# A hybrid decoder layer: the input projection on rows that are not normed, with 1/rms applied to its results

## The chip, the cores and the metric

The kernel is one program on one core of a Trainium2 chip. The core has five engines that run their own instruction streams and meet at semaphores: TensorE (PE; its weight loads are listed as PEld), VectorE (DVE), ScalarE (ACT), GpSimd (POOL) and SyncE (SP). Sixteen DMA engines move data between the chip's memory and the core's on-chip memory (SBUF). Matrix products land in PSUM, eight banks of 128 partitions by 2 KB. The metric is the device time of one launch in microseconds (us), lower is better.

## The reference

One decoder layer over 256 tokens of width 2048, all in float32. What matters here, in the reference's own terms:

```python
h = rmsnorm(x, norm1_g[l])                       # x * rsqrt(mean(x*x) + EPS) * g
(c_a, c_g, g_q, g_k, g_v, g_g, g_low, f_q, f_k, f_v, f_f) = jnp.split(h @ w_in[l], split_points, axis=-1)
y_conv = conv_mixer(c_a, c_g, ...)               # a * sigmoid(gate), causal conv of 31 taps, layer norm, silu
y_gla = gla_mixer(g_q, g_k, g_v, g_g, g_low, ...)  # gated linear attention, 4 heads, chunks of 64
y_fox = fox_mixer(f_q, f_k, f_v, f_f, ...)       # attention with a forget gate, 4 heads
x = x + concatenate([y_conv, y_gla, y_fox]) @ w_out[l]
x = x + hier_moe(rmsnorm(x, norm2_g[l]), ...)    # 4 groups of 8 experts, 2 experts for a token
return rmsnorm(x, final_norm_g)
```

The factor 1/rms belongs to a row (a token), so (x / rms * g) @ w_in equals ((x * g) @ w_in) / rms, row by row.

## The kernel before

The program is written out by hand: each engine's stream is a Python function, and the order of the lines is the order of execution. There is no scheduler. The stages are the input projection, the three mixers, the output projection, the router, and a loop over blocks of tokens for the experts.

**Getting x into shape.** SyncE loads x in two halves of 128 tokens into `y` (semaphores `x_in[0]`, `x_in[1]`), then halves of 512-column slices of `w_in` into the three buffers of `wbuf` (2.10 MB each, `w_full`). ScalarE squares each half of x and sums (L537), VectorE makes the mean (L792), ScalarE the root (L541), VectorE the reciprocal `r1` and the scaled rows in `mixT` (L795, L796). TensorE turns these rows, 32 transposes of 128 by 128 into eight PSUM banks (L1226), and VectorE evicts them, times the norm's weight g, to `hT` (L802). `ident` is the identity matrix that transposes need; GpSimd makes it among its other constants.

**Products in parts.** float32 data are split into a part that fits the type float32r and a rest. ScalarE copies `hT` to `x_hi` (L567), VectorE subtracts to make `x_lo` (L811). For a weight half j, `split_hi(j)` on ScalarE (L572) and `split_lo(j)` on VectorE (L818) do the same into `w_split`. A tile is then three passes: high weights by high x, high weights by low x, low weights by high x. `x_hi` lies in the same memory as `y`, so it may only be written once all of x has been turned.

**The transposed projection.** Six slices of `w_in` (conv inputs, gates, queries, keys) are computed with the weights as the stationary operand, so that columns end on partitions and tokens along the free axis. That is a loop of two iterations of three slices m, each slice in two halves of 8 k-steps, each half in four column chunks c (`tile`, L1232 to L1252, matmuls at L1246). The first half of all, j = 0, is not split: it uses `wbuf` and `hT` as they are, in full float32. Each matmul in float32 shows as two instructions. Results gather in banks 4 to 7; ScalarE copies them to `projT` (L587), the fourth chunk's copy after one more `split_hi`. TensorE's next slice waits for these copies (`proj_read`, L1238), and at the turn of the loop for all of the first iteration (L1240). The stream ends near 177 us.

**Behind it.** TensorE turns the parameter rows that came in by DMA (it waits for twelve transfers, `params_in`, L1307), multiplies the narrow `w_small` (L1314), and goes on with `tokens()` (L1296): the rest of `w_in`, now with x as the stationary operand and tokens on partitions, in between the mixers' own small products. ScalarE reads those results (`read_proj`, L600). GpSimd waits for `x_lo_moved` (L503) and builds `bias_k` and `bias_q`, which VectorE completes (from L867) for the forgetting attention's scores.

**Parameters.** Nineteen small transfers, among them `w_small` and the router's weights with rows of 16, 32 and 64 bytes, are issued from ScalarE's queue (L544 to L560), between the two roots (L541) and the copies to `x_hi` (L567).

Of the kernel before, what the change touches and what calls it, by code (L numbers as in the profile page):

```python
# [28 lines left out]
ALU = mybir.AluOpType  # L29
# [3 lines left out]
P = 128  # L33
EPS = 1e-6
# [3 lines left out]
def hybrid_layer(nc, x, norm1_g, w_in, conv_w, conv_b, conv_ln_g, conv_ln_b, gla_w2, gla_b2, gla_norm_g,  # L38
# [47 lines left out]
    with ExitStack() as ctx:  # L86
# [36 lines left out]
        eps = sb("eps", [P, 1])  # L123
        convbT, lngT, lnbT, b2T = (vecT[:, CC * n:CC * (n + 1)] for n in range(4))
# [96 lines left out]
        xs_made = sem("xs_made")  # L221
# [250 lines left out]
        def _(pool):  # L472
# [3 lines left out]
            def step(ins):  # L476
# [4 lines left out]
            nc.gpsimd.memset(ident[:, :], 0.0)  # L481
# [9 lines left out]
            nc.gpsimd.affine_select(out=ident[:, :], in_=ident[:, :], compare_op=ALU.not_equal, fill=1.0,  # L491
                                    base=0, pattern=[[-1, P]], channel_multiplier=1).then_inc(consts_made, 1)
# [8 lines left out]
            nc.gpsimd.tensor_copy(count[:, :], count_i).then_inc(consts_made, 1)  # L501

# [18 lines left out]
        def _(act):  # L521

            def row(ap):
                return ap.rearrange("a (r p) -> (a r) p", p=P)

# [19 lines left out]
            act.dma_start(w_small[:, :, 32:32 + RANK], small[:, :, O_LOW:O_LOW + RANK]).then_inc(params_in, 16)  # L545
            act.dma_start(w2[32:32 + RANK, :], gla_w2[0]).then_inc(params_in, 16)  # L546
            act.dma_start(fox_bias[:, :], fox_f_b.rearrange("a h -> h a")).then_inc(params_in, 16)
            r0 = 0
            for v in (conv_b, conv_ln_g, conv_ln_b, gla_b2, gla_norm_g, norm2_g):
                n = v.shape[1] // P  # L550
                act.dma_start(vec_rows[r0:r0 + n, :], row(v)).then_inc(params_in, 16)
                r0 += n
            act.dma_start(tap_rows, conv_w[0].rearrange("k (r p) -> (k r) p", p=P)).then_inc(params_in, 16)
            act.dma_start(g2T[:, :], norm2_g[0].rearrange("(p k) -> p k", k=KD)).then_inc(params_in, 16)
            act.dma_start(wr[:, :, 0:NG], router_group_w[0].rearrange("(k p) g -> p k g", p=P)).then_inc(router_in, 16)
            for g in range(NG):
                act.dma_start(wr[:, :, NG + EPG * g:NG + EPG * (g + 1)],
                              router_expert_w[0, g].rearrange("(k p) e -> p k e", p=P)).then_inc(router_in, 16)
            act.dma_start(br[:, 0:NG], router_group_b.partition_broadcast(P).rearrange("p a g -> p (a g)")).then_inc(router_in, 16)
            act.dma_start(br[:, NG:NG + NE], router_expert_b.rearrange("a g e -> a (g e)").partition_broadcast(P)  # L560
                          .rearrange("p a g -> p (a g)")).then_inc(router_in, 16)
# [217 lines left out]
        def _(dve):  # L779
# [41 lines left out]
            for j in range(1, T_HALVES + 1):  # L821
                split_lo(j)
# [849 lines left out]
```

## Time and profile before

| | us |
|---|---|
| median of 3 runs | 1365.37 |
| lowest, highest | 1364.4, 1368.15 |
| the profiled execution, its own time | 1364.35 |
| its span | 1362.6 |

| engine | busy us | share of the span |
|---|---|---|
| TensorE | 1156.8 | 85% |
| TensorE weight loads | 655.1 | 48% |
| VectorE | 520.6 | 38% |
| ScalarE | 278.2 | 20% |
| GpSimd | 11.4 | 1% |

The profile is one execution; its trace begins at 0 and covers the span. Busy shares are averages over stages with different limits: in the first 50 us TensorE has long gaps, up to about 350 us it is nearly always busy, and in the expert loop after 470 us the DMA engines move about 425 GB/s. In the trace's rows, a time in square brackets is how long the engine had been idle before, and after the arrow what released it. Rows with SPq, ACTq or POOLq are instructions of an engine's own queue, such as the issue of a transfer; an issue can take long. The granted clock of TensorE has two levels, 2.4 GHz (1.00) and 1.2 GHz (0.50); a number in between is a mean over the window.

### The profile page before, as it was taken

To read this page: it belongs to the slowest core of one execution; us is meant where nothing else is said; L and a number is where in the kernel's file an instruction comes from. 1 tells how busy PE (TensorE), PEld (TensorE's weight loads), DVE (VectorE), ACT (ScalarE), POOL (GpSimd) and SP (SyncE) were. 2 spreads that over 40 slices of the span, in tenths; PEclk is the share of its full clock that TensorE was granted. 3 is DMA by queue.
4 is the path that set the end of the run, shared out by engine and by line. 5 is a ranking of instruction groups with operands and counts; after the bars stand their busy time and mean duration, and the time that the engine had idled before them with its cause. 6 is when DMAs were issued, how large, how long until landed. Compare 5 with 4: busy or idle time off the path is not lost.

```text
span 1362.6 us, 21364 instructions
## 1 busy us (share of the span) xinstructions
PE 1156.8 (85%) x8070; PEld 655.1 (48%) x8071; DVE 520.6 (38%) x902; ACT 278.2 (20%) x379; POOL 11.4 (1%) x32
## 2 busy tenths in 40 slices
PE   5799999999999887777779899878787777879886
PEld 4699978876467533333333333433333333333432
DVE  2533359993333343222332412423332222332423
ACT  2433366323331210001011111001100001111012
POOL 1000010000000000000000000000000000000000
PEclk9899999999999899989999999989899898999999
DMA  8454543556138399999999998999999999999993
GB/s 257 131 186 169 179 146 124 186 194 238 62 124 335 135 427 425 428 424 425 429 426 428 426 424 352 404 426 429 426 426 428 424 426 425 428 429 424 429 423 148
DMA packets 81380, 448.71 MB, mean 329 GB/s; under 512 B 18590, under 2 KB 18748, under 8 KB 49996
## 3 DMA queue, kind: packets, MB, share of 16 engines
q1 hardware_dynamic: 65952, 446.71, 80.0%
q10 hardware_dynamic: 15404, 1.66, 0.9%
q8 instruction: 18, 0.29, 0.1%
q14 instruction: 6, 0.05, 0.0%
HBM read 446.25 MB, written 2.10 MB: 329 GB/s over the span
## 4 chain that ended last, share of the span: by engine, by line
PE 53%; DMA 35%; DVE 4%; ACT 3%; issue 3%; ACTq 2%; SPq 1%; DVEq 0%
DMA wbuf<-in_ffn_w_up 34%; PE bank L1561 16%; PE bank L1246 9%; PE bank L1593 5%; PE bank L1296 5%; PE bank L1328 4%; PE bank L1581 4%; PE bank L1348 3%; PE bank L1536 2%; DVE w_split L818 1%; PE bank L1548 1%; ACT w_split L572 1%; ACTq L546 1%; SPq L413 1%; PE bank L1487 1%
## 5 line engine op out<-in xcount | busy, mean ns | idle before, releaser
L1561 PE MATMUL bank<-wbuf,arena 128*32 128x256 f32 (+1 forms) x3520 | 285.9, 447 | 116.8 <-DMA wbuf<-in_ffn_w_up 71.4
L1561 PEld LDWEIGHTS bank<-wbuf,arena 128*32 128x32 f32 (+1 forms) x3520 | 137.1, 125 | 273.3 <-issue 146.3
L1593 PE MATMUL bank<-arena 128*128 128x512 f32 x480 | 213.2, 597 | 26.6 <-ACT arena L739 26.6
L1201 DVE TENSOR_TENSOR y<-bank,y 128x512 f32<-128x512 f32 x240 | 166.0, 692 | 136.1 <-PE bank L1593 136.1
L1155 DVE TENSOR_TENSOR arena<-bank,arena 128x128 f32<-128x128 f32 (+1 forms) x30 | 9.4, 314 | 419.8 <-ACT arena L734 419.8
L1593 PEld LDWEIGHTS bank<-arena 128*128 128x128 f32 x480 | 88.9, 190 | 153.1 <-issue 153.1
L729 ACT ACTIVATE arena<-bank 128x256 f32<-128x256 f32 (+1 forms) x30 | 12.6, 419 | 570.3 <-PE bank L1561 570.3
L1581 PE MATMUL bank<-wbuf,arena 128*32 128x512 f32 (+1 forms) x960 | 126.9, 596 | 1.6 <-DMA wbuf<-in_ffn_w_down 1.6
L818 DVE TENSOR_TENSOR w_split<-wbuf,w_split 128x4096 fp32r<-128x4096 f32 x21 | 92.8, 4423 | 73.0 <-ACT w_split L572 72.9
L1246 PE MATMUL bank<-x_hi,w_split 128*128 128x256 f32 x704 | 93.1, 285 | 10.9 <-ACT w_split L572 8.6
L1246 PEld LDWEIGHTS bank<-x_hi,w_split 128*128 128x128 f32 x704 | 88.5, 194 | 11.7 <-ACT w_split L572 9.0
L572 ACT ACTIVATE w_split<-wbuf 128x4096 fp32r<-128x4096 f32 x21 | 75.9, 3621 | 64.9 <-DMA wbuf<-in_w_in 64.9
L1296 PE MATMUL bank<-w_split,x_hi 128*128 128x512 f32 x320 | 77.1, 393 | 0.0
L1581 PEld LDWEIGHTS bank<-wbuf,arena 128*32 128x32 f32 (+1 forms) x960 | 34.2, 114 | 73.1 <-issue 65.8
L1536 PE MATMUL bank<-mixT,arena 128*32 128x512 f32 (+1 forms) x496 | 67.7, 594 | 0.0
L1296 PEld LDWEIGHTS bank<-w_split,x_hi 128*128 128x128 f32 x320 | 59.4, 188 | 13.4 <-issue 1.1
L1328 PE MATMUL bank<-wbuf,mixT 128*128 128x512 f32 x128 | 55.5, 593 | 1.6 <-ACT mixT L673 1.6
L1161 DVE COPY arena<-bank 32x256 f32<-32x256 f32 (+1 forms) x110 | 45.7, 415 | 24.2 <-PE bank L1644 23.1
L739 ACT ACTIVATE arena<-bank 128x512 f32<-128x512 f32 x35 | 20.4, 596 | 160.7 <-PE bank L1581 160.7
L1246 PE MATMUL bank<-x_lo_first,w_split 128*128 128x256 f32 x352 | 50.0, 285 | 0.0
L846 DVE SCALAR_TENSOR_TENSOR arena<-arena,tapT 128x255 f32<-128x255 f32 (+29 forms) x120 | 46.3, 469 | 0.0
L1246 PEld LDWEIGHTS bank<-x_lo_first,w_split 128*128 128x128 f32 x352 | 46.0, 195 | 0.0
(293 smaller groups left out, 810.5 us busy)
## 6 DMA issues: line engine op xcount, KB each, us to landing
wbuf<-in_ffn_w_gate SPq DMA_DIRECT2D x60, 2048.0 KB, 18.2
wbuf<-in_ffn_w_up SPq DMA_DIRECT2D x60, 2048.0 KB, 22.7
wbuf<-in_ffn_w_down SPq DMA_DIRECT2D x60, 2048.0 KB, 22.0
wbuf<-in_w_in SPq DMA_DIRECT2D x22, 2048.0 KB, 7.7
wbuf<-in_w_out SPq DMA_DIRECT2D x8, 2048.0 KB, 8.2
y<-in_x SPq DMA_DIRECT2D x4, 1024.0 KB, 8.6
result<-y SPq DMA_DIRECT2D x4, 512.0 KB, 2.8
arena<-in_final_norm_g ACTq DMA_DIRECT2D x1, 1024.0 KB, 7.3
```

Of the source, the lines that this page charges most:

```text
L572: nc.scalar.activation(w_split[:, j % 3, 1, :], wbuf[:, j % 3, 0, :], ACT.Copy).then_inc(w_hi_made, 1)
L818: V.tensor_tensor(w_split[:, j % 3, 0, :], wbuf[:, j % 3, 0, :], w_split[:, j % 3, 1, :].bitcast(F32), ALU.subtract).then_inc(w_lo_made, 1)
L846: V.scalar_tensor_tensor(conv_y[:, a + s:b], conv_u[:, a:b - s], w, conv_y[:, a + s:b], ALU.mult, ALU.add).then_inc(tap, 1)
L1161: ins = V.tensor_copy(selwT[S][S * j:S * (j + 1), j, :], bank[0][0:S, 0:T])
L1201: V.tensor_tensor(cols, bank[1 + s % 3][:, :], cols, ALU.add).then_inc(y_added, 1)
L1246: ins = mm(dst, w_part[:, b, w_half, at_k:at_k + P], x_part[:, 8 * half + k, :], start=(half == 0 and p == 0 and k == 0), stop=(half == 1 ...
L1296: ins = mm(bank[n % 3][:, :], x_part[:, 8 * half + k, t * P:(t + 1) * P], w_split[:, j % 3, w_half, k * COLS:(k + 1) * COLS], start=(half ...
L1328: ins = mm(bank[(34 + n) % 3][:, :], mixT[:, k, t * P:(t + 1) * P], wbuf[:, b, k // 8, k % 8 * COLS:(k % 8 + 1) * COLS], start=(first and ...
L1536: ins = mm(bank[7 * g][S * j:S * (j + 1), :], sel[:, t, 0:S], h2[:, t, g, j], start=(t == 0), stop=(t == TT - 1), skip_group_check=True)
L1561: ins = mm(bank[4][S * j:S * (j + 1), 0:width], xTe[:, kk * S:(kk + 1) * S], wbuf[:, b, j // (J // 2), a:a + width], start=(kk == 0), stop ...
L1581: ins = mm(bank[6 + g][S * j:S * (j + 1), :], hTe[:, q * S:(q + 1) * S], wbuf[:, 2, q // 2, a:a + COLS], start=(q == 0), stop=(q == QF - 1 ...
L1593: mm(bank[1 + s % 3][:, :], selwT[S][:, c // groups, t * P:(t + 1) * P], o_sb[:, c % groups * COLS:(c % groups + 1) * COLS], start=True, s ...
```

## The change

Rows are no longer normed ahead of the projection. TensorE turns the raw rows of `y` as soon as each half of x has landed, after eight matmuls on the identity. `hT` then holds x times g. The mean, root and reciprocal (`r1`) are made beside that. After the unsplit half tile TensorE multiplies `r1`, spread over 128 columns, by the identity, which puts 1/rms of token t into column t of bank 3 on all partitions; VectorE copies it to `r_spread`. VectorE, no longer ScalarE, reads the transposed results and multiplies by `r_spread`; ScalarE's reads of the other results take `r1` as their scale, since there tokens lie on partitions. The nineteen parameter transfers are issued from GpSimd, ahead of its wait for `x_lo_moved`. `ident` is GpSimd's first constant.

The diff, cut to what is spoken of:

```diff
+        r_spread = sb("r_spread", [P, T])
...
-        xs_made = sem("xs_made")
+        r_made = sem("r_made")
+        r_turned = sem("r_turned")
+        r_copied = sem("r_copied")
...
-            nc.gpsimd.memset(ident[:, :], 0.0)
+            step(nc.gpsimd.memset(ident[:, :], 0.0))
+            nc.gpsimd.affine_select(out=ident[:, :], in_=ident[:, :], compare_op=ALU.not_equal, fill=1.0,
...
+            small = w_in[0].rearrange("(p k) c -> p k c", k=KD)
+            pool.dma_start(w_small[:, :, 0:FH], small[:, :, O_FF:O_FF + FH]).then_inc(params_in, 16)
+            pool.dma_start(w_small[:, :, 32:32 + RANK], small[:, :, O_LOW:O_LOW + RANK]).then_inc(params_in, 16)
+            pool.dma_start(w2[32:32 + RANK, :], gla_w2[0]).then_inc(params_in, 16)
+            pool.dma_start(fox_bias[:, :], fox_f_b.rearrange("a h -> h a")).then_inc(params_in, 16)
...
+            for v in (conv_b, conv_ln_g, conv_ln_b, gla_b2, gla_norm_g, norm2_g):
+                n = v.shape[1] // P
+                pool.dma_start(vec_rows[r0:r0 + n, :], row(v)).then_inc(params_in, 16)
+                r0 += n
+            pool.dma_start(tap_rows, conv_w[0].rearrange("k (r p) -> (k r) p", p=P)).then_inc(params_in, 16)
+            pool.dma_start(g2T[:, :], norm2_g[0].rearrange("(p k) -> p k", k=KD)).then_inc(params_in, 16)
...
+            for g in range(NG):
+                pool.dma_start(wr[:, :, NG + EPG * g:NG + EPG * (g + 1)],
+                              router_expert_w[0, g].rearrange("(k p) e -> p k e", p=P)).then_inc(router_in, 16)
...
             pool.wait_ge(x_lo_moved, 1)
             nc.gpsimd.memset(bias_k[:, :, :].bitcast(F32), 0.0)
...
-            for t in range(TT):
-                act.wait_ge(mean1, t + 1)
-                nc.scalar.activation(rt1[:, t:t + 1], ms1[:, t:t + 1], ACT.Sqrt).then_inc(root1, 1)
-
-            small = w_in[0].rearrange("(p k) c -> p k c", k=KD)
-            act.dma_start(w_small[:, :, 0:FH], small[:, :, O_FF:O_FF + FH]).then_inc(params_in, 16)
...
             act.wait_ge(xs_turned, 2 * KD // 4)
+            act.wait_ge(sumsq1, TT)
             for g in range(4):
                 act.wait_ge(xT_made, 5 + g)
                 nc.scalar.activation(x_hi[:, 4 * g:4 * g + 4, :], hT[:, 4 * g:4 * g + 4, :], ACT.Copy).then_inc(x_hi_made, 1)
+            act.wait_ge(mean1, 1)
+            nc.scalar.activation(rt1, ms1, ACT.Sqrt).then_inc(root1, 1)
 
             def split_hi(j):
 
@@ -573,19 +575,8 @@
                                      ACT.Copy).then_inc(w_hi_made, 1)
 
 
-            split_hi(1)
-            for m in range(T_HALVES // 2):
-                split_hi(2 * m + 2)
-                for c in range(CC):
-                    if c == CC - 1:
-                        split_hi(2 * m + 3)
-                        act.wait_ge(w_free[(2 * m + 1) % 3], (2 * m + 1) // 3 + 1)
-                    else:
-                        act.wait_ge(proj_done, m * (CC - 1) + c + 1)
-
-                    at_t = (m % 3 * 2 + m // 3) * CC + c
-                    nc.scalar.activation(projT[:, at_t * T:(at_t + 1) * T], bank[4 + c][:, 0:T],
-                                         ACT.Copy).then_inc(proj_read, 1)
+            for j in range(1, T_HALVES + 2):
+                split_hi(j)
...
-                nc.scalar.activation(dst, bank[n % 3][:, :], func).then_inc(proj_read, 1)
-
+                nc.scalar.activation(dst, bank[n % 3][:, :], func, scale=r1[:, n % TT:n % TT + 1]).then_inc(proj_read, 1)
+
+            act.wait_ge(r_made, 1)
             act.wait_ge(small_done, 1)
             nc.scalar.activation(x_lo[1][:, :, :], x_lo[0][:, :, :].bitcast(F32), ACT.Copy).then_inc(x_lo_moved, 1)
+            act.wait_ge(proj_read, 6 * CC)
             nc.scalar.activation(conv_y, conv_y, ACT.Sigmoid).then_inc(sig_made, 1)
...
-            for t in range(TT):
-                dve.wait_ge(sumsq1, t + 1)
-                V.tensor_scalar(ms1[:, t:t + 1], ss1[:, t:t + 1], 1.0 / D, EPS, ALU.mult, ALU.add).then_inc(mean1, 1)
-            for t in range(TT):
-                dve.wait_ge(root1, t + 1)
-                link(V.reciprocal(r1[:, t:t + 1], rt1[:, t:t + 1]))
-                V.tensor_scalar(mixT[:, 8 * t:8 * t + 8, :].rearrange("p a b -> p (a b)"), y[:, t, :],
-                                r1[:, t:t + 1], None, ALU.mult).then_inc(xs_made, 1)
             dve.wait_ge(g1_in, 16)
...
+            dve.wait_ge(sumsq1, TT)
+            V.tensor_scalar(ms1, ss1, 1.0 / D, EPS, ALU.mult, ALU.add).then_inc(mean1, 1)
...
+            dve.wait_ge(root1, 1)
+            V.reciprocal(r1, rt1).then_inc(r_made, 1)
...
-            for j in range(1, T_HALVES + 1):
-                split_lo(j)
+            split_lo(1)
+            dve.wait_ge(r_turned, 1)
+            V.tensor_copy(r_spread[:, :], bank[3][:, 0:T]).then_inc(r_copied, 1)
+            for m in range(T_HALVES // 2):
+                split_lo(2 * m + 2)
+                if m == 0:
+                    dve.wait_ge(r_copied, 1)
+                for c in range(CC):
+                    if c == CC - 1:
+                        dve.wait_ge(w_free[(2 * m + 1) % 3], (2 * m + 1) // 3 + 1)
+                    else:
+                        dve.wait_ge(proj_done, m * (CC - 1) + c + 1)
+
+                    at_t = (m % 3 * 2 + m // 3) * CC + c
+                    V.tensor_tensor(projT[:, at_t * T:(at_t + 1) * T], bank[4 + c][:, 0:T], r_spread[:, :],
+                                    ALU.mult).then_inc(proj_read, 1)
+                if 2 * m + 3 <= T_HALVES:
+                    split_lo(2 * m + 3)
             dve.wait_ge(rows_turned, 1)
             V.tensor_copy(vecT[:, :], bank[3][:, 0:NVEC])
             V.tensor_copy(tapT[:, :], bank[3][:, P:P + TAPS * CC]).then_inc(vecs_made, 1)
 
             dve.wait_ge(small_done, 1)
-            V.tensor_copy(lowT[32:32 + RANK, :], bank[3][32:32 + RANK, 0:T])
-            link(V.tensor_scalar(ftmp[0:FH, T:2 * T], bank[3][0:FH, 0:T], fox_bias[:, 0:1], None, ALU.add))
+            V.tensor_tensor(lowT[32:32 + RANK, :], bank[3][32:32 + RANK, 0:T], r_spread[32:32 + RANK, :], ALU.mult)
+            link(V.tensor_tensor(ftmp[0:FH, T:2 * T], bank[3][0:FH, 0:T], r_spread[0:FH, :], ALU.mult))
+            link(V.tensor_scalar(ftmp[0:FH, T:2 * T], ftmp[0:FH, T:2 * T], fox_bias[:, 0:1], None, ALU.add))
             V.scalar_tensor_tensor(ftmp[0:FH, 0:T], ftmp[0:FH, T:2 * T], -1.0, ftmp[0:FH, T:2 * T], ALU.mult, ALU.min).then_inc(f_abs, 1)
             V.tensor_scalar(ftmp[0:FH, T:2 * T], ftmp[0:FH, T:2 * T], 0.0, None, ALU.min).then_inc(small_read, 1)
             split_lo(13)
...
+            def keep_warm(n):
+
+                for _ in range(n):
+                    mm(bank[6][:, 0:P], ident[:, :], ident[:, :], start=True, stop=True)
+
             pe.wait_ge(consts_made, 1)
-            xs = mixT[:, :, :].rearrange("p a b -> p (a b)").rearrange("p (t d k) -> p t d k", t=TT, k=KD)
+            keep_warm(8)
+            xs = y[:, :, :].rearrange("p t (d k) -> p t d k", k=KD)
             for n in range(2 * KD // 4):
                 t = n // 4
                 if n % 4 == 0:
-                    pe.wait_ge(xs_made, t + 1)
+                    pe.wait_ge(x_in[t], 16)
                 for i in range(4):
                     ins = nc.tensor.transpose(bank[n][:, i * P:(i + 1) * P], xs[:, t, :, n % 4 * 4 + i], ident[:, :])
                 ins.then_inc(xs_turned, 1)
...
+                                pe.wait_ge(r_made, 1)
+                                for t in range(TT):
+                                    ins = mm(bank[3][:, t * P:(t + 1) * P], r1[:, t:t + 1].to_broadcast([P, P]),
+                                             ident[:, :], start=True, stop=True)
+                                ins.then_inc(r_turned, 1)
```

ScalarE's stream from the transfers to the first reads of results (`x_hi` is made at L567 in both kernels; `w_split` are the high parts of weight halves). Before:

```order
L554 DMA g2T<-in_norm_g 128x16
L555 DMA wr<-in_router_group_w 128x16x4
L557 DMA wr<-in_router_expert_w 128x16x8 x4
L559 DMA br<-in_router_group_b 128x4
L560 DMA br<-in_router_expert_b 128x32
L567 ACTIVATE x_hi<-hT 128x1024 x4
L572 ACTIVATE w_split<-wbuf 128x4096 x2
L587 ACTIVATE arena<-bank 128x256 x3
```

Now:

```order
L550 DMA g1T<-in_norm_g 128x16
L561 ACT_TABLE_LOAD
L561 ACTIVATE mixT,stat<-y 128x2048 x2
L567 ACTIVATE x_hi<-hT 128x1024 x4
L569 ACT_TABLE_LOAD
L569 ACTIVATE stat<-stat 128x2
L574 ACTIVATE w_split<-wbuf 128x4096 x13
L595 ACTIVATE x_lo_then<-x_lo_first 128x4096
```

No transfer stands between the squares and `x_hi`; the root comes behind `x_hi`, and thirteen high parts follow each other with no read between them.

VectorE's stream over the transposed projection (`arena` holds `projT`, and further down the small gate inputs). Before:

```order
L802 TENSOR_TENSOR hT<-bank,g1T 128x4x128 x8
L811 TENSOR_TENSOR x_lo_first<-hT,x_hi 128x1024 x4
L818 TENSOR_TENSOR w_split<-wbuf,w_split 128x4096 x12
L824 COPY vecT<-bank 128x34
L825 COPY tapT<-bank 128x124
L828 COPY arena<-bank 16x256
L829 TENSOR_SCALAR arena<-bank,fox_bias 4x256
```

Now:

```order
L787 TENSOR_TENSOR hT<-bank,g1T 128x4x128 x8
L793 TENSOR_SCALAR stat<-stat 128x2
L798 TENSOR_TENSOR x_lo_first<-hT,x_hi 128x1024 x4
L802 RECIPROCAL stat<-stat 128x2
L807 TENSOR_TENSOR w_split<-wbuf,w_split 128x4096
L812 COPY r_spread<-bank 128x256
L807 TENSOR_TENSOR w_split<-wbuf,w_split 128x4096
L824 TENSOR_TENSOR arena<-bank,r_spread 128x256 x4
L807 TENSOR_TENSOR w_split<-wbuf,w_split 128x4096 x2
```

The reads stand between the low parts, four after every second one; this pair of rows goes on to the end of the six slices.

## Rows read from the trace of the kernel before

**Rows 1.** The page: its span and its chain by engine and line.

```profile
span 1362.6 us, 21364 instructions
...
PE 53%; DMA 35%; DVE 4%; ACT 3%; issue 3%; ACTq 2%; SPq 1%; DVEq 0%
```

**Rows 2.** The chain of waits, first 300 us: start, length, what.

```profile
50.11 53.08 PE bank L1246 x440
...
107.42 69.37 PE bank L1246 x576
```

**Rows 3.** Timeline, 0 to 60 us: start, length, engine, line, operation, idle before.

```profile
4.12 0.39 POOL L501 CAST count<-arena 128x256 f32<-128x256 int32 x1
5.92 1.91 ACT L537 ACTIVATE mixT<-y 128x2048 f32<-128x2048 f32 x1 [3.39 <-DMA y<-in_x]
...
8.41 1.91 ACT L537 ACTIVATE mixT<-y 128x2048 f32<-128x2048 f32 x1 [0.49 <-DMA y<-in_x]
...
10.64 0.63 ACTq L544 DMA_DIRECT2D arena<-in_w_in  x1
...
13.60 5.86 PE L1226 MATMUL bank<-ident,mixT 128*128 128x128 f32 x32 [13.60 <-DVE mixT L796]
...
21.27 15.77 PE L1246 MATMUL bank<-hT,wbuf 128*128 128x256 f32 x64 [1.82 <-DVE hT L802]
...
37.47 0.62 ACTq L560 DMA_DIRECT2D br<-in_router_expert_b  x1
38.20 3.90 ACT L567 ACTIVATE x_hi<-hT 128x1024 fp32r<-128x1024 f32 x4 [26.17 <-issue]
...
45.65 2.07 PE L1246 MATMUL bank<-x_hi,w_split 128*128 128x256 f32 x8 [8.61 <-ACT w_split L572]
```

**Rows 4.** TensorE's waits, 60 to 180 us: total, times, longest.

```profile
PE bank L1246 <- ACT arena L587: 1.4, 1, 1.4
```

**Rows 5.** TensorE's timeline at L1515, 442 to 460 us.

```profile
443.27 5.18 PE L1515 MATMUL bank<-ident 128*128 128x128 f32 x44
```

**Rows 6.** Groups of instructions, 0 to 60 us: busy time, mean ns, idle before.

```profile
L572 ACT ACTIVATE w_split<-wbuf 128x4096 fp32r<-128x4096 f32 x3 | 10.7, 3604 | 0.0
...
L818 DVE TENSOR_TENSOR w_split<-wbuf,w_split 128x4096 fp32r<-128x4096 f32 x2 | 8.8, 4422 | 1.7 <-ACT w_split L572 1.7
...
L802 DVE TENSOR_TENSOR hT<-bank,g1T 128x512 f32<-128x512 f32 x8 | 5.3, 688 | 0.6 <-PE bank L1226 0.5
```

**Rows 7.** By window: last, the granted clock, the DMA share and GB/s.

```profile
2.00:8.40 6.40, 0.00 (x0) 0.00 (x0) 0.15 (x1) 2.53 (x3) 2.27 (x11) 1.00 0.91 362
8.40:11.30 2.90, 0.00 (x0) 0.00 (x0) 0.15 (x1) 2.87 (x3) 0.00 (x0) 1.00 1.05 399
16.00:24.00 8.00, 6.18 (x29) 5.43 (x28) 4.14 (x7) 0.00 (x0) 0.00 (x0) 0.84 1.11 351
```

**Rows 8.** The same by window for line L1246 alone: instructions of PE and PEld.

```profile
21.27:25.50 4.23, 4.23 (x12) 3.41 (x13) 0.60 1.16 315
25.50:37.04 11.54, 11.54 (x54) 9.83 (x52) 1.00 0.50 37
```

**Rows 9.** VectorE's timeline, 180 to 210 us.

```profile
185.29 0.47 DVE L829 TENSOR_SCALAR arena<-bank,fox_bias 4x256 f32<-4x256 f32 x1
...
190.90 1.31 DVE L851 TENSOR_TENSOR arena<-arena 128x1024 f32<-128x1024 f32 x1 [0.15 <-ACT arena L604]
...
203.31 0.28 DVE L867 CAST bias_q<-F_rows 4x256 fp32r<-4x256 f32 x1
```

**Rows 10.** TensorE's timeline, 237 to 238 us.

```profile
237.65 0.49 PE L1387 MATMUL bank<-arena 128*128 128x128 f32 x2 [0.21 <-DVE arena L924]
```

**Rows 11.** DMA queues, 0 to 60 us: packets, MB, share of 16 engines.

```profile
q10 hardware_dynamic: 15260, 0.61, 15.4%
```

**Rows 12.** GpSimd's timeline, 186 to 212 us.

```profile
188.55 0.95 POOL L504 MEMSET bias_k<- 128x1024 f32 x1 [184.04 <-ACT x_lo_then L603]
...
194.66 0.34 POOL L512 MEMSET bias_q<- 4x256 f32 x1
```

More of the change, by code:

```diff
@@ L479, in step @@
                 pool.wait_ge(pool_step, steps[0])
-            nc.gpsimd.memset(ident[:, :], 0.0)
+            step(nc.gpsimd.memset(ident[:, :], 0.0))
+            nc.gpsimd.affine_select(out=ident[:, :], in_=ident[:, :], compare_op=ALU.not_equal, fill=1.0,
+                                    base=0, pattern=[[-1, P]], channel_multiplier=1).then_inc(consts_made, 1)
             nc.gpsimd.memset(before[:, :], 1.0)
@@ L490, in _ @@
             step(nc.gpsimd.iota(count_i, pattern=[[1, T]], base=0, channel_multiplier=0))
-            nc.gpsimd.affine_select(out=ident[:, :], in_=ident[:, :], compare_op=ALU.not_equal, fill=1.0,
-                                    base=0, pattern=[[-1, P]], channel_multiplier=1).then_inc(consts_made, 1)
             nc.gpsimd.affine_select(out=before[:, :], in_=before[:, :], compare_op=ALU.is_gt, fill=0.0,
@@ L501, in _, with row @@
             nc.gpsimd.tensor_copy(count[:, :], count_i).then_inc(consts_made, 1)
+            def row(ap):
+                return ap.rearrange("a (r p) -> (a r) p", p=P)
+            small = w_in[0].rearrange("(p k) c -> p k c", k=KD)
[3 more added lines that the diff above has]
+            pool.dma_start(fox_bias[:, :], fox_f_b.rearrange("a h -> h a")).then_inc(params_in, 16)
+            r0 = 0
+            for v in (conv_b, conv_ln_g, conv_ln_b, gla_b2, gla_norm_g, norm2_g):
[4 more added lines that the diff above has]
+            pool.dma_start(g2T[:, :], norm2_g[0].rearrange("(p k) -> p k", k=KD)).then_inc(params_in, 16)
+            pool.dma_start(wr[:, :, 0:NG], router_group_w[0].rearrange("(k p) g -> p k g", p=P)).then_inc(router_in, 16)
+            for g in range(NG):
+                pool.dma_start(wr[:, :, NG + EPG * g:NG + EPG * (g + 1)],
+                              router_expert_w[0, g].rearrange("(k p) e -> p k e", p=P)).then_inc(router_in, 16)
+            pool.dma_start(br[:, 0:NG], router_group_b.partition_broadcast(P).rearrange("p a g -> p (a g)")).then_inc(router_in, 16)
+            pool.dma_start(br[:, NG:NG + NE], router_expert_b.rearrange("a g e -> a (g e)").partition_broadcast(P)
+                          .rearrange("p a g -> p (a g)")).then_inc(router_in, 16)
             pool.wait_ge(x_lo_moved, 1)
@@ L521, in _ @@
         def _(act):
-            def row(ap):
-                return ap.rearrange("a (r p) -> (a r) p", p=P)
             act.dma_start(g1T[:, :], norm1_g[0].rearrange("(p k) -> p k", k=KD)).then_inc(g1_in, 16)
@@ L538, in _ @@
                                      ACT.Square, accum_out=ss1[:, t:t + 1]).then_inc(sumsq1, 1)
-            for t in range(TT):
-                act.wait_ge(mean1, t + 1)
-                nc.scalar.activation(rt1[:, t:t + 1], ms1[:, t:t + 1], ACT.Sqrt).then_inc(root1, 1)
-            small = w_in[0].rearrange("(p k) c -> p k c", k=KD)
-            act.dma_start(w_small[:, :, 0:FH], small[:, :, O_FF:O_FF + FH]).then_inc(params_in, 16)
[L545 to L561, printed above, removed]
             act.wait_ge(xs_turned, 2 * KD // 4)
+            act.wait_ge(sumsq1, TT)
             for g in range(4):
@@ L1511, in _ @@
             ins.then_inc(logits_done, 1)
-            def keep_warm(n):
-                for _ in range(n):
-                    mm(bank[6][:, 0:P], ident[:, :], ident[:, :], start=True, stop=True)
             keep_warm(22)
```

## The prediction, made before the changed kernel ran

> **What bounds the kernel now.** I read the page first: its chain gives TensorE 53% and DMA 35% of 1362.6 us [rows 1]. The chain of waits shows that up to 176.8 us nearly all of it is line 1246, the transposed input projection: 440 instructions from 50.11 us, 576 from 107.42 us [rows 2]. Below 50 us TensorE is not the bound. The timeline tells why [rows 3]: ScalarE has squared both halves of x by 10.4 us, then stands in its own queue issuing 19 parameter transfers, from 10.64 (L544) to 38.09 us (end of L560), and only then makes x_hi (38.20). TensorE, with turned rows since 21.27 us, does the one half tile that needs no split (15.77 us, to 37.04), then idles 8.61 us until 45.65. Each later half runs three passes per column chunk: x_hi by w_hi, x_lo by w_hi, x_hi by w_lo; the third pass first starts at 50.11. Between 60 and 180 us TensorE waits 1.4 us for line 587, and for nothing else by a microsecond [rows 4]. So a microsecond won ahead of 50.11 should be won at the end, if weights, parameters and VectorE keep up.
>
> **The anchor.** I work out when that first third pass (50.11 before) starts, and carry the difference on.
>
> *x turned.* The halves of x are there at 5.92 and 8.41 us [rows 3]. The two squares of 1.91 us, the root, two reciprocals and the two scalings leave the path. GpSimd makes the identity ahead of its other constants, so it is there early; the 8 warming matmuls are 16 instructions, 1.9 us at L1515's 5.18/44 = 0.118 us [rows 5], or 3.9 at 0.246 (15.77/64, L1246), done before 5.92 either way. 32 transposes took 5.86 us, 0.183 each: the first 16 end at 8.85, the second at 11.8, and one eviction of 0.69 [rows 6] makes 12.5. At half clock I allow 13.4.
>
> *w_in's first half.* This comes later, so it is the new start. 2.32 MB had moved from 2 to 8.4 us, 1.16 MB more to 11.3 [rows 7]. x (2.10 MB) and this half (2.10 MB) need 4.19 MB: before, about 13.0 us plus 0.7 that x also took from last byte to its user, 13.7. Now small packets come in from about 5 us, as GpSimd's last constant ends at 4.51 [rows 3]. With small packets beside them the queues moved 351 GB/s instead of 399 [rows 7]; at that rate from 5.5 us on the half lands at 14.3. Bounds: 13.7 (no contention) to 15.7 (double the loss).
>
> *The unsplit half tile.* 15.77 us before, with the granted clock at a mean of 0.60 for its first 4.23 us and 1.00 after [rows 8]. All at 2.4 GHz it would be 15.77 − 4.23 × 0.40 = 14.1. TensorE is busier ahead of it now, but still idles some 2 us; I take 15.0, with 14.1 and 15.8 as ends. It ends at 29.3.
>
> *Its cover.* x_hi (4 copies, 3.90 us) ends near 17, the root and r1 follow within some 2 us. w_in's second half lands near 20.3 (another 2.10 MB at 351 GB/s); its high part takes 3.60 and its low part 4.42 us [rows 6], to 28.3. The third pass needs it at 31.7: hidden, with 3 us to spare. It becomes the bound if that half lands after 23.7.
>
> *New on TensorE.* Spreading r1 over a bank: two fp32 matmuls, four instructions of 0.118 us, 0.5 us; r1 is ready long before. No bound but 0.4 to 0.8. Then two passes of 8 instructions at 69.37/576 = 0.120 us, 1.9 us [rows 2].
>
> Sum: 14.3 + 15.0 + 0.5 + 1.9 = 31.7 us, against 50.11: 18.4 us earlier.
>
> **The projection loop.** ScalarE loses 24 copies out of PSUM, VectorE gets them as multiplications by r_spread. VectorE has two 4.42 us splits per two halves of 11.5 us (96 instructions of 0.120), so four reads of about 0.47 (L829, also out of PSUM [rows 9]) fit; nothing for them. At the loop's turn TensorE waited 1.4 us because ScalarE did a whole split before the fourth copy. VectorE now reads it at once, some 0.5 us: 0.9 gained, bounds 0.4 and 1.0.
>
> **Behind the loop.** Reads with a scale out of r1 replace unscaled ones in the same number: nothing, ±0.2. VectorE gets one more operation (fox logits times r_spread) before it splits a weight half: 0.5 us, of which the 0.15 us it waited before L851 is cover [rows 9]. Its chain runs without rest into L1387, where TensorE already waits 0.21 us [rows 10], so 0.35 us is lost; bounds 0 and 0.6. From there on all starts earlier by one amount, the experts' loads too.
>
> **Sum.** 18.4 + 0.9 − 0.35 = 18.95 us off the profiled execution's 1364.35 us: 1345.4. The median of the runs is 1365.37, 1.0 higher, so I predict **1346 us**. Ends of the terms: 13.7, 14.1 and 0.4 give 20.0 + 1.0, 1344.4; 15.7, 15.8 and 0.8 give 15.9 + 0.4 − 0.6 = 15.7, 1349.7.
>
> **Rivals.**
>
> *A, the queue moves the cost to the weights (12%).* The small packets took 15.4% of 60 us on all 16 engines, 9.2 us [rows 11]. If they all get in ahead of w_in's second half, that lands at about 18.9 + 9.2 = 28.1 instead of 20.3; splits to 36.1; the third pass starts there, 14.0 us earlier than before: 1350.8. Against it: with three weight halves moving, the 351 GB/s was all they took.
>
> *B, GpSimd is too slow at it (slower, 10%).* On ScalarE the issues took 27.45 us for some 15,100 packets, 1.8 ns each [rows 3, 11]. No row shows GpSimd issuing one. It must then build bias_k and bias_q, 6.45 us from 188.55 to 195.0 [rows 12], which VectorE takes at 203.31 [rows 9]; that moves to about 184, so GpSimd must be free by 178, 173 us after it starts: 11.5 ns a packet. Beyond that each microsecond is lost, and from 13 ns on the kernel is slower than before by over 0.3%; at 14 ns GpSimd ends near 216 and the time is about 1384. Against it: a factor of 6 over ScalarE's price.
> The Trainium skill speaks for this rival: "DMA: Bandwidth & Descriptors", section "SWDGE vs HWDGE vs iDMA", says that transfers issued from GpSimd have their descriptors computed by software on its cores, those issued from ScalarE by hardware. "SBUF — State Buffer", section "SBUF: two separate sides", adds that this software cannot write them while VectorE runs a copy in a two-port mode. No row of this trace shows either. What VectorE runs below 170 us after the change is nearly all subtractions and multiplications with two inputs, where the second rule names copies.
>
> *C, the early gain is larger (10%).* Warm clock throughout and weights undisturbed, as in the sum's lower end: 1342 to 1344.4.
>
> *D, nothing measurable (3%).* The gain is taken back by a wait in the loop that I don't see, say VectorE's reads held by a split whose weights are late: 1362 to 1368. Against: a buffer of w_in comes round after two halves, 23 us, and its chain is 6.0 + 0.7 for the load, 3.60 and 4.42 for the splits, 14.7.
>
> **Chances.** Forecast 65%, A 12, B 10, C 10, D 3. The range 1342 to 1352 takes in the forecast, A and C, which leaves B, D and some misses of size. No change can be told from one within 0.3%, about 4 us. Faster by over that 0.88 (the forecast, A, C and what B leaves below 12 ns), the same 0.03, slower 0.09.
>
> **What the changed trace would show.** TensorE's transposes starting near 6 us, the unsplit half near 14.3, and the 128×256 stream unbroken from there to about 158 us; x_hi near 13 on ScalarE, no issue rows between; r1's matmuls right behind the unsplit half with no wait; a wait of about 0.5 us at the loop's turn near 88 us; GpSimd's transfers over well before 170 us. The prediction is wrong if the unsplit half starts after 16 us, if TensorE waits for a split of w_in's second half, or if VectorE waits for bias_begun.

## The result, and the profile of the changed kernel

The changed kernel took 1353.2 us (median of 6 runs, 1352.23 to 1355.38), the kernel before 1369.28 us beside it (6 runs, 1364.4 to 1372.14): a ratio of 0.9882, 95% interval 0.9864 to 0.9901. So it is faster by about 1.2%, and 7 us slower than the 1346 us of the forecast, 1.2 us outside the range. The profiled execution took 1352.6 us (span 1350.6) against 1364.35 (1362.6) before, 11.75 us less where the sum had 18.95.

The page of the changed kernel: its span, its DMA queues, and its chain. A line of queues gives packets, MB and the share of 16 engines' time.

```profile
span 1350.6 us, 21402 instructions
...
q1 hardware_dynamic: 65952, 446.71, 80.9%
q0 software_dynamic: 720, 0.60, 0.3%
q10 hardware_dynamic: 288, 1.06, 0.2%
...
PE 55%; DMA 35%; DVE 4%; issue 3%; ACT 2%; SPq 1%; DVEq 0%; ACTq 0%
```

The small transfers now go through a queue called q0, in 720 packets, where ScalarE's queue q10 had carried the same transfers in one packet for each piece of 16 to 512 bytes (15,260 packets in the first 60 us, [rows 11]). TensorE's part of the chain went from 53 to 55%.

The timeline of the changed kernel, 0 to 60 us (start, length, engine, line, operation, idle before and what ended it):

```profile
4.62 1.31 POOL L511 DMA_DIRECT2D arena<-in_w_in  x1
...
5.96 5.59 PE L1238 MATMUL bank<-ident,y 128*128 128x128 f32 x32 [0.62 <-DMA y<-in_x]
...
11.60 3.90 ACT L567 ACTIVATE x_hi<-hT 128x1024 fp32r<-128x1024 f32 x4 [1.08 <-DVE hT L787]
...
17.11 15.50 PE L1258 MATMUL bank<-hT,wbuf 128*128 128x256 f32 x64 [5.55 <-DMA wbuf<-in_w_in]
...
18.48 0.56 POOL L527 DMA_DIRECT2D br<-in_router_expert_b  x1
30.32 3.62 ACT L574 ACTIVATE w_split<-wbuf 128x4096 fp32r<-128x4096 f32 x1 [13.31 <-DMA wbuf<-in_w_in]
...
32.44 0.61 PE L1284 MATMUL bank<-ident,stat 128*128 128x128 f32 x4
33.97 4.42 DVE L807 TENSOR_TENSOR w_split<-wbuf,w_split 128x4096 fp32r<-128x4096 f32 x1 [16.40 <-ACT w_split L574]
...
33.99 1.22 PE L1258 MATMUL bank<-x_hi,w_split 128*128 128x256 f32 x8 [0.94 <-ACT w_split L574]
...
38.45 2.18 PE L1258 MATMUL bank<-x_hi,w_split 128*128 128x256 f32 x16 [2.29 <-DVE w_split L807]
```

Read against [rows 3]: TensorE turns x from 5.96 us instead of 13.60, ScalarE makes x_hi at 11.60 instead of 38.20, GpSimd is done with its issues at 19.04. Those steps came out as forecast. But the unsplit half tile starts at 17.11 us, after TensorE has waited 5.55 us for w_in's first half, and ScalarE gets w_in's second half only at 30.32, after 13.31 us of waiting for its transfer. Its high part ends at 33.94, its low part at 38.4, and there the first third pass starts: 38.45 us, where I had 31.7 and the kernel before 50.11. That is 6.75 of the 7.2 us by which this execution missed its sum. Two of the signs that the prediction had named for being wrong are there: the unsplit half starts after 16 us, and TensorE waits for a split of w_in's second half.

TensorE's waits up to 400 us in the changed kernel (total, times, longest), with the one that answers to [rows 4]:

```profile
PE bank L1258 <- DMA wbuf<-in_w_in: 5.5, 1, 5.5
PE bank L1258 <- DVE w_split L807: 2.3, 1, 2.3
...
PE bank L1258 <- DVE arena L824: 0.5, 1, 0.5
...
PE bank L1405 <- DVE arena L930: 0.2, 1, 0.2
```

The wait at the loop's turn is 0.5 us now. Before, it was 1.4 for line 587 [rows 4]; the 0.2 us ahead of L1405 are those of [rows 10].

### The profile page after: what moved, and what is told of

Same layout as the page of the kernel before. It is cut to its first block, busy times and chain, and to the rows that moved or that the text cites. A ratio compares the mean times of both kernels' runs of the same rounds, so it can differ in the third digit from the quotient of the medians.

```text
span 1350.6 us, 21402 instructions
## 1 busy us (share of the span) xinstructions
PE 1161.1 (86%) x8090; PEld 657.5 (49%) x8091; DVE 527.1 (39%) x924; ACT 271.4 (20%) x354; POOL 26.4 (2%) x51
## 4 chain that ended last, share of the span: by engine, by line
PE 55%; DMA 35%; DVE 4%; issue 3%; ACT 2%; SPq 1%; DVEq 0%; ACTq 0%
DMA wbuf<-in_ffn_w_up 33%; PE bank L1574 16%; PE bank L1258 9%; PE bank L1606 6%; PE bank L1314 5%; PE bank L1594 4%; PE bank L1346 4%; PE bank L1366 3%; PE bank L1549 2%; DMA wbuf<-in_w_in 2%; DVE w_split L807 1%; PE bank L1561 1%; SPq L417 1%; ACT arena L716 1%; PE bank L1505 1%
```

## Where the weights were held up

Windows of both kernels, the granted clock, the DMA share and GB/s at the end of each line. The changed kernel first:

```profile
10.50:14.00 3.50, 1.06 (x10) 0.87 (x8) 3.50 (x6) 2.42 (x4) 3.50 (x6) 1.00 0.99 197
...
18.00:20.50 2.50, 2.50 (x8) 2.00 (x8) 0.00 (x0) 0.00 (x0) 1.04 (x2) 0.60 1.12 106
20.50:24.00 3.50, 3.50 (x18) 3.09 (x17) 0.00 (x0) 0.00 (x0) 0.00 (x0) 1.00 1.12 115
```

The kernel before:

```profile
10.50:14.00 3.50, 0.40 (x2) 0.43 (x3) 2.07 (x5) 1.51 (x3) 0.00 (x0) 1.00 1.06 388
18.00:20.50 2.50, 1.46 (x13) 1.26 (x11) 2.36 (x4) 0.00 (x0) 0.00 (x0) 1.00 1.11 352
20.50:24.00 3.50, 2.73 (x7) 2.17 (x8) 0.12 (x1) 0.00 (x0) 0.00 (x0) 0.63 1.10 350
```

In both the DMA engines are busy throughout (share about 1.0 or above), but in the changed kernel they moved 197, 106 and 115 GB/s where they had moved 388, 352 and 350. The two dips follow GpSimd's two groups of issues with many pieces: the narrow columns of w_in (4,096 pieces of 16 and 64 bytes, issued 4.62 to 7.07) and the router's weights (10,240 pieces of 16 and 32 bytes, 12.20 to 17.95). The packets tell how. The DMA queues of the changed kernel, 18 to 24.5 us:

```profile
q1 hardware_dynamic: 211, 0.43, 82.1%
q0 software_dynamic: 198, 0.26, 25.9%
```

and of the kernel before, 19 to 25 us:

```profile
q1 hardware_dynamic: 998, 2.01, 94.8%
q10 hardware_dynamic: 1389, 0.03, 16.0%
```

In both, a packet of weights (q1) and a packet of small pieces come about in turn, 211 to 198 and 998 to 1,389. ScalarE's queue put one piece into a packet, so by these counts a packet of weights waited for one or two pieces. GpSimd's queue put many into one: 14,898 pieces in 720 packets, 21 on average. In its window above, 198 packets carried 0.26 MB, which at 32 bytes a piece is an estimated 41 pieces each. The counts agree with what the Trainium skill says ("DMA: Bandwidth & Descriptors", section "SWDGE vs HWDGE vs iDMA"): packets of up to 64 descriptors, and an engine that changes queues only between packets.

How many pieces got in beside the weights differs too: 1,389 in 6 us on ScalarE's queue, some 8,100 in 6.5 us on GpSimd's (198 times 41). ScalarE's queue was not slow in itself. The queues of the kernel before, 34 to 37 us, with no weights moving:

```profile
q10 hardware_dynamic: 5245, 0.17, 94.7%
```

These are some 1,750 pieces a microsecond, against 230 beside the weights. That turns between packets are the cause of the lower rate rests on these counts, and no run separates fuller packets from an earlier issue. What the runs below do show is that the small pieces cost the time.

## Experiments

Two theories and their rivals are named in the expectations, P against Q on the weights, S against R on which part of the change gives the gain. The kernel before ran beside each.

### GpSimd's transfers wait for w_in's second half

```diff
+            pool.wait_ge(w_full[1][0], 16)
             pool.dma_start(w_small[:, :, 0:FH], small[:, :, O_FF:O_FF + FH]).then_inc(params_in, 16)
```

> GpSimd waits until w_in's second half has landed before it issues any parameter transfer. Theory P (the transfers of small pieces hold the DMA engines while x and w_in's first two halves come in, and so set the first third pass at 38.45 us): the unsplit half starts at about 13.8 us instead of 17.11, the second half lands near 19 instead of 30.32, the first third pass starts near 31.5, and the time is 6 to 7.5 us below the changed kernel. Rival Q (the weights are late for another reason, such as TensorE and ScalarE reading early, or transfers on SP's own queue): both landings stay within 1 us of 17.11 and 30.32 and the time stays within 1.5 us of the changed kernel.

Measured: 1344.51 us (1343.67 to 1344.67), ratio to the kernel before 0.9819 (0.9792 to 0.9847), 8.7 us below the changed kernel. Its timeline:

```profile
13.90 14.08 PE L1259 MATMUL bank<-hT,wbuf 128*128 128x256 f32 x64 [2.07 <-DMA wbuf<-in_w_in]
...
20.56 3.62 ACT L575 ACTIVATE w_split<-wbuf 128x4096 fp32r<-128x4096 f32 x1 [3.29 <-DMA wbuf<-in_w_in]
20.83 1.31 POOL L512 DMA_DIRECT2D arena<-in_w_in  x1 [16.16 <-DMA wbuf<-in_w_in]
...
30.18 2.08 PE L1259 MATMUL bank<-x_hi,w_split 128*128 128x256 f32 x16
```

The first half lands at 13.9, the second at 20.56, the first third pass starts at 30.18. Q falls, and P's mechanism holds, with 8.7 us where it asked for 6 to 7.5; 1.4 of them are the unsplit half, 14.08 us long here instead of 15.50 (below). A second set of runs of this kernel, further down, gives 6.9 us. One wait makes this the faster version: it beats both kernels.

### Only the router's transfers wait

```diff
+            pool.wait_ge(w_full[1][0], 16)
             pool.dma_start(wr[:, :, 0:NG], router_group_w[0].rearrange("(k p) g -> p k g", p=P)).then_inc(router_in, 16)
```

> Only the seven router transfers wait for w_in's second half; the twelve others go out as in the changed kernel. Theory P: the unsplit half still starts near 17.1 us, the second half lands near 22 us, the first third pass starts behind the unsplit half at about 17.1 + 15.5 + 0.6 + 1.9 = 35.1 us, so 3 to 3.5 us below the changed kernel. Rival Q: no change.

Measured: 1349.3 us, ratio 0.9858 (0.9829 to 0.9886), 3.9 below the changed kernel.

```profile
17.14 15.63 PE L1259 MATMUL bank<-hT,wbuf 128*128 128x256 f32 x64 [5.41 <-DMA wbuf<-in_w_in]
...
23.73 3.62 ACT L575 ACTIVATE w_split<-wbuf 128x4096 fp32r<-128x4096 f32 x1 [6.55 <-DMA wbuf<-in_w_in]
...
34.96 2.08 PE L1259 MATMUL bank<-x_hi,w_split 128*128 128x256 f32 x16
```

The unsplit half starts at 17.14 as in the changed kernel, so the twelve early transfers hold the first half by 3.2 us (17.14 against 13.90). The second half lands at 23.73 instead of 30.32, so the seven router transfers hold it by 6.6 us. Three doses of pieces, none, 4,402 and 14,898, and landings of the second half at 20.56, 23.73 and 30.32: 9.76 us over 14,898 pieces is 10.5 ns of one engine's time for a piece (9.76 × 16 / 14,898), and 11.5 for the first 4,402. For ScalarE's queue there is a number by another measure, the time its packets took: 15.4% of 60 us for 15,260 packets [rows 11], 9.7 ns each. The two are near each other, but that a piece costs the same on either queue is not shown. By the share GpSimd's 720 packets took 7.0% of the first 60 us in the changed kernel and 12.5% in this run, 4.5 and 8.1 ns a piece for the same pieces, so a share depends on what runs beside it.

### Only the parameter transfers moved, and only the rows changed

The two parts of the change apart. First the kernel before with its transfers issued from GpSimd, at the place where the changed kernel has them:

```diff
-            act.dma_start(w_small[:, :, 0:FH], small[:, :, O_FF:O_FF + FH]).then_inc(params_in, 16)
...
+            pool.dma_start(w_small[:, :, 0:FH], small[:, :, O_FF:O_FF + FH]).then_inc(params_in, 16)
```

> The kernel before with one part of the change: the parameter transfers issued from GpSimd; rows are still normed ahead of turning. Theory S (nearly all the gain comes from freeing ScalarE's queue): x_hi starts near 21.5 us instead of 38.2, the second half of w_in lands near 30 and sets the first third pass at 38.5 to 39.5, the loop's turn still costs 1.4 us, so the time is 0.5 to 2 us above the changed kernel. Rival R (the gain comes from turning raw rows): the time stays within 4 us of the kernel before.

Then the changed kernel with its transfers on ScalarE's queue:

```diff
-            pool.dma_start(w_small[:, :, 0:FH], small[:, :, O_FF:O_FF + FH]).then_inc(params_in, 16)
...
+            act.dma_start(w_small[:, :, 0:FH], small[:, :, O_FF:O_FF + FH]).then_inc(params_in, 16)
...
             act.wait_ge(xs_turned, 2 * KD // 4)
...
+            pe.wait_ge(consts_made, 2)
```

The last line, and the same one in the kernel with the transfers on SP below, makes TensorE wait for GpSimd's constants (done by 4.7 us) ahead of the matmuls on the narrow columns, since the transfers no longer stand behind them.

> The changed kernel with its parameter transfers back on ScalarE's queue, between the squares and x_hi. Theory S: ScalarE reaches x_hi at about 38 us, the root with its table load comes behind it, so the first third pass starts near 51.5 us, and 0.9 us comes back at the loop's turn: within 2 us of the kernel before. Rival R: at least 8 us below the kernel before.

Measured: 1353.41 us for the first (ratio 0.9881, 0.9851 to 0.9911), the time of the full change; 1371.24 us for the second (ratio 1.0014, 0.9998 to 1.0029), the time of the kernel before. The first is 0.2 us above the full change by the medians and 0.95 by the profiled executions, where theory S had 0.5 to 2. The timeline of the first:

```profile
19.34 3.90 ACT L566 ACTIVATE x_hi<-hT 128x1024 fp32r<-128x1024 f32 x4 [7.30 <-PE bank L1225]
...
21.12 14.08 PE L1245 MATMUL bank<-hT,wbuf 128*128 128x256 f32 x64 [1.82 <-DVE hT L801]
30.43 3.62 ACT L571 ACTIVATE w_split<-wbuf 128x4096 fp32r<-128x4096 f32 x1 [7.19 <-DMA wbuf<-in_w_in]
...
38.56 2.18 PE L1245 MATMUL bank<-x_hi,w_split 128*128 128x256 f32 x16 [1.45 <-DVE w_split L817]
```

It turns x 7.6 us later than the changed kernel and starts the unsplit half 4.0 us later, and yet its first third pass starts at 38.56, 0.11 us later: both wait for the second half of w_in, at 30.43 and 30.32. (x_hi starts at 19.34 us here, 2 us earlier than expected, which changes nothing for that reason.) The timeline of the second, with raw rows:

```profile
14.08 15.77 PE L1258 MATMUL bank<-hT,wbuf 128*128 128x256 f32 x64 [1.95 <-DMA wbuf<-in_w_in]
...
30.96 10.18 ACTq L557 DMA_DIRECT2D wr<-in_router_expert_w  x4
...
42.96 3.90 ACT L567 ACTIVATE x_hi<-hT 128x1024 fp32r<-128x1024 f32 x4 [32.43 <-issue]
...
48.81 1.23 PE L1284 MATMUL bank<-ident,stat 128*128 128x128 f32 x4 [18.97 <-DVE stat L802]
...
56.39 2.17 PE L1258 MATMUL bank<-x_hi,w_split 128*128 128x256 f32 x16 [0.83 <-DVE w_split L807]
```

The unsplit half starts at 14.08, and then TensorE waits 18.97 us, for r1 first, since ScalarE comes to x_hi only at 42.96 and to the root behind it. The first third pass starts at 56.39, 4.9 us later than the 51.5 expected. In time, S holds and R falls: with the weights so late, all of the gain is ScalarE's free queue. ScalarE's issues ended at 42.8 us here, not 38 as expected: one group of four took 10.18 us where it had taken 5.33 in the kernel before. The load of w_in's fourth half, which comes at the end of the unsplit half, was issued at 29.88 us instead of 37.07 and ran beside that group; that it is the cause is not shown. So turning raw rows gained nothing here, in a kernel that puts the root behind a late x_hi.

Whether raw rows are worth something once the small pieces are out of the way was not run by itself: no run has the wait with rows normed ahead. An estimate from the rows: there the unsplit half would start at 21.12 us and end at 35.20, and the third pass would start some 2 us later, near 37.2, against 30.18 with the wait and raw rows. By that, raw rows are some 7 of the 8.3 us by which the wait moved the third pass.

### How far back the transfers may go, and which queue they may take

The kernel with the wait was run again as the measure for three more, all on one chip.

> The kernel in which GpSimd waits for w_in's second half, once more, as the measure for the three beside it: profiled span within 2 us of 1341.7.

Measured: 1346.32 us (1343.97 to 1347.61), span of the profiled one 1344.7. So this kernel's own spread from set to set is near 2 us, and the wait is worth 6.9 to 8.7 us. In this profiled execution the first third pass starts at 31.68 us, behind an unsplit half of 15.72, and with 30.18 in the first one 1.5 us of the 3.0 between the two spans is there.

```diff
-            pool.wait_ge(w_full[1][0], 16)
+            pool.wait_ge(w_full[0][0], 32)
```

> GpSimd waits until w_in's fourth half has landed (about 40 us) before it issues the parameter transfers. Theory P (what counts is that no small pieces move while x and the first two halves of w_in come in): the same as with the wait for the second half, within 1 us, since nothing asks for the parameters before about 156 us. Rival: a further gain of over 1.5 us, if small pieces beside the third and fourth halves still cost something, or a loss, if the parameters come in too late.

Measured: 1345.83 us (ratio to the kernel before 0.9846, 0.9824 to 0.9868; the one above 0.9842). The same within that spread. Small pieces beside the third and fourth halves cost nothing that shows.

For the next one the calls stand in SP's stream, behind the load of the third half:

```diff
             for j in range(HALVES):
                 src, off = chunks[j // 2]
+                if j == 3:
+                    sp.dma_start(w_small[:, :, 0:FH], small[:, :, O_FF:O_FF + FH]).then_inc(params_in, 16)
...
                 if j >= 3:
                     sp.wait_ge(w_free[j % 3], j // 3)
```

> The changed kernel with the parameter transfers issued from SP's queue, behind the first three halves of w_in and ahead of the fourth. The small pieces stand in the same queue behind the weights, so the first third pass starts near 30.2 us as with the wait. But SP's queue takes room for some 14,900 pieces, and as on ScalarE an issue is held back until there is room: I expect SP free for the fourth half only at 36 to 40 us instead of 28, that half landed near 46, split by 54, where its third pass is due at 53. Theory: 0 to 2 us above the kernel with the wait. Rival (an issue on SP costs nothing to what follows): within 0.5 us of it.

Measured: 1345.58 us (ratio 0.9836, 0.9814 to 0.9857). SP's queue in its trace, the fourth half's load:

```profile
37.50 15.84 SPq L417 DMA_DIRECT2D wbuf<-in_w_in  x3
```

SP was held until 37.45 us, as expected, and the fourth half was issued 8 us after TensorE had freed its buffer. It reached ScalarE at 46.05 and was split by 54.13, and no wait of TensorE shows: the third pass that needs it came later than the 53 us I had worked out, because the unsplit half took 15.77 us in this execution. The time is 0.7 us below the kernel beside it where the theory had 0 to 2 above, so the rival is nearer. But by an estimate with an unsplit half of 14.08 that third pass would have been due 1.7 us earlier, near 53.0, about 1 us ahead of the split's end.

### The warming matmuls

```diff
-            keep_warm(8)
```

in the kernel with the wait for w_in's second half.

> The kernel with the wait for w_in's second half, without the eight warming matmuls. Theory W (they decide the clock of the unsplit half tile): the half runs partly at 1.2 GHz and takes 15.5 to 15.8 us instead of 14.08, the time rises by 1.4 to 1.7 us. Rival: the same time within 0.7 us; the kernel before with only its parameters moved had no such matmuls and did that half in 14.08 us.

Measured: 1343.31 us (1342.76 to 1344.83), the one with them 1346.32 (1343.97 to 1347.61). No loss, so W falls. The unsplit half tile and TensorE's granted clock (third from the end in a line of windows) in the kernel with warming and the wait, in its repeated run:

```profile
13.76 15.72 PE L1259 MATMUL bank<-hT,wbuf 128*128 128x256 f32 x64 [3.34 <-DMA wbuf<-in_w_in]
```

```profile
13.90:18.00 4.10, 4.10 (x12) 3.37 (x13) 2.86 (x4) 1.94 (x3) 0.00 (x0) 0.61 1.05 386
```

The same window in its first run:

```profile
13.90:18.00 4.10, 4.10 (x19) 3.63 (x20) 3.92 (x5) 3.35 (x4) 0.00 (x0) 1.00 1.05 387
```

Without warming:

```profile
5.85 5.15 PE L1238 MATMUL bank<-ident,y 128*128 128x128 f32 x32 [5.85 <-DMA y<-in_x]
...
13.66 14.08 PE L1258 MATMUL bank<-hT,wbuf 128*128 128x256 f32 x64 [2.66 <-DMA wbuf<-in_w_in]
```

One kernel took 14.08 us with the clock granted in full (1.00) and 15.72 with a mean of 0.61 in the first 4.1 us; the difference, 1.64, is 4.1 × 0.4. Over all profiled executions, the half took 14.08 (twice), 15.50, 15.63, 15.72 and 15.77 (twice) us with the eight matmuls ahead, and 14.08 (four times) and 15.77 (once, the first profile of before) without them. So both values come with and without warming. My term was 15.0 with ends of 14.1 and 15.8, and those ends are the two values. What decides between them I leave open.

### The spread of the kernel before

The kernel before varied by 9 us over all its runs (1364.4 to 1373.53), the changed one by 3.2. Unchanged, it was looked at twice more.

> The kernel before, looked at once more. Its runs spread from 1364.4 to 1373.5 us, those of the kernel with only the parameters moved over 3 us. Theory C (ScalarE's issues, which end at 38.1 us in the first profile, just as the load of w_in's fourth half begins at 37.0, are stretched by up to 5 us where they meet that load, as in the kernel with raw rows only): a profile with a longer time shows the issues ending later by the same amount, and no other stage changed by over 1 us. Rival: the issues end near 38 us in all of them and the time is lost in the expert loop.

> The same once more: theory C, the end of the issues and the time move together; rival, they don't.

Measured: 1365.7 us and 1371.42 us, one execution each. ScalarE and its queue in the slower one:

```profile
30.67 4.73 ACTq L557 DMA_DIRECT2D wr<-in_router_expert_w  x4
...
35.43 4.53 ACTq L559 DMA_DIRECT2D br<-in_router_group_b  x1
39.99 0.46 ACTq L560 DMA_DIRECT2D br<-in_router_expert_b  x1
40.55 3.90 ACT L567 ACTIVATE x_hi<-hT 128x1024 fp32r<-128x1024 f32 x4 [28.60 <-issue]
```

and SyncE's queue in the same execution:

```profile
34.84 0.37 SPq L413 DMA_DIRECT2D wbuf<-in_w_in  x1
```

L559, 1.17 us long in the first profile, took 4.53 us here. The load of w_in's fourth half was issued 0.6 us ahead of it, as the unsplit half had taken 14.08 us; in the first profile, with 15.77, it was issued at 37.07. The faster execution met the load too, issued at 35.29 and 0.2 us ahead of L559, and there L559 took 1.34. So a stretch where issues and load meet fits, and what decides whether it comes is open.

The issues end at 40.45 us instead of 38.09, 2.4 us later. TensorE, idle for 13.2 us instead of 8.61, did its next 440 instructions in 55.30 us instead of the 53.08 of the first profile [rows 2]: up to 55 us its granted clock was 0.50, where the first profile had 1.00 from 50 us on.

```profile
52.00:55.00 3.00, 2.53 (x12) 0.50 0.02 5
```

By the end of the output projection it was 4.6 us behind the first profile, at the end 7.1; the other 2.5 came up in the expert loop. The faster one ended its issues at 37.37, 0.7 us before the first profile, and yet took 1.35 us longer, with 2.0 lost in the expert loop. So C as it was put, the end of the issues and the time moving by the same amount and no other stage by over 1 us, does not hold. The issues account for 2.4 us of the 7.1, with the clock behind them for 4.6, and the first profile's expert loop was the shortest of the three. The first profile of before, at 1364.35 us, is the shortest of all its executions, so the 11.75 us between the profiled executions is less than the 16 between the medians (1369.28 and 1353.2).

## The prediction, step by step

- **x turned.** 12.5 us forecast; the last eviction ended at 12.76, and x_hi began at 11.60, as it needs only part of them. Right.
- **w_in's first half.** 14.3 forecast with a bound of 15.7, 17.11 measured. This is the first step that failed. I took the price of small pieces from 351 against 399 GB/s [rows 7], rows in which they came one to a packet, and doubled the loss as the end. The step from ScalarE's queue to GpSimd's changed the packets, and no row of the kernel before shows that; twice a price from another queue was no bound. The term was also added up too low: from 5.5 us on at 351 GB/s, [rows 7] give 14.5 to 14.8 us, not 14.3. The nearest row on the amount was the 9.2 us of all engines' time [rows 11], and for this transfer only the first 4,402 pieces counted: 3.2 us.
- **Its cover.** I had the second half at 20.3 us and called it hidden "with 3 us to spare", with the threshold at 23.7. The landing was 10 us off: 30.32. With the unsplit half starting late the threshold itself had moved to about 27 (17.11 + 15.50 + 0.6 + 1.9, less the two splits), and 30.32 was past either. This is the step that set the time: a load that I had put at nothing because it was covered came out as the bound, and with the two splits behind it gave 38.45, 6.75 us late.
- **Rival A** was this mechanism, at 12% and 1350.8 us. It priced the pieces at 9.2 us (9.76 measured) on a landing of 18.9 us without them (20.56 measured), so its third pass was 2.35 us early. What I held against it, that in the kernel before 351 GB/s was all they took, was the mistake: beside those weights ScalarE's queue had moved few pieces, by 25 us only 2,237 of its 15,260 packets. The queue that took its place got more of them in while the first weights moved. I should have asked what the new queue's pieces would collide with, and had the number for it.
- **The unsplit half.** 15.0, measured 15.50, and 14.08 to 15.77 over all runs.
- **r1's matmuls, 0.5 us.** 0.61 by the timeline, and no wait of their own. In this kernel they were covered by the wait for the weights.
- **The loop.** Third pass to the loop's turn gained 0.86 us more (107.42 before, 94.90 now, against 50.11 and 38.45); 0.9 forecast. VectorE's reads took no place.
- **Behind the loop.** 0.35 us lost forecast; L1405 starts at 225.41, which is 12.24 us earlier where the loop's turn was 12.52 earlier: 0.28. From there the 12.2 us went through to the end but for 0.2 (the spans differ by 12.0): the carry-over held.
- **Rival B** fell. GpSimd needed 14.42 us for all nineteen issues, 1.0 ns a piece, less than ScalarE's 1.8. Nothing of VectorE's work held it up: 2,048 pieces took 1.16 us to issue (L512) while VectorE was idle, and the four router transfers of 2,048 each took 4.58 beside its subtractions. A copy on VectorE, which the prediction had feared, did not run during the issues.
- **The whole sum, with its assumption made true.** With weights undisturbed its lower end was 13.7, 14.1 and 0.4, a gain of 21.0; the kernel with the wait gave 20.7 in its first profiled execution (1364.35 to 1343.67) and 17.7 in the second. The 20.7 had the unsplit half at 14.08, as the lower end has it. The path was right, the supply of weights was not.

## What to carry to other kernels

Moving transfers to another queue moves their bytes in time: work out from the old trace what they cost the DMA engines in all, and put that whole price beside what now moves at the same time. Transfers of many small pieces belong behind the first weights on which an engine waits; one wait on those weights' semaphore was worth 6.9 to 8.7 us here and cost nothing later. And take the two parts of a change apart before crediting either: here one gave everything, and the other nothing as long as it was alone or the weights were late.

## What the runs showed of the hardware that I had not expected

- GpSimd's queue packs many small pieces into one packet (14,898 into 720), and the DMA engines took its packets and those of the weights about one to one (198 to 211); the engines then moved 106 to 115 GB/s in all. Beside ScalarE's queue, at one piece a packet, they moved 350.
- GpSimd issued 2,048 pieces in about 1.2 us, a few in 0.5. On ScalarE an issue could take far longer than its own pieces explain: L546, with 16 pieces, held it for 8.97 us behind two transfers of 2,048 pieces each. I read that as a wait for room in the queue; no row shows it directly.
- VectorE's short operation at L793 took 0.71 us while GpSimd issued 2,048 pieces (L522), and 0.15 or 0.16 in the seven runs of its variants in which GpSimd issued nothing beside it. That is one instruction, off the path, and not explained.
- The same half tile of the same kernel ran in 14.08 or 15.72 us by the clock granted in that execution, with warming matmuls ahead.
